# Two-layer hybrid decoder trunk: half of layer two's up weights cast one slot earlier, and a share of the weight casts moved from GpSimd to VectorE

## The chip, the cores and the metric

One Trainium2 chip, all 8 cores. Each core runs the same program on 2 of the 16 sequences; nothing is exchanged between cores. The metric is the device time of the slowest core, in microseconds (us). TensorE (PE) multiplies matrices, VectorE (DVE), ScalarE (ACT) and GpSimd (POOL) work on tiles of 128 partitions, and SyncE (SP) issues most DMAs; ACT issues the loads of x and the stores of y.

## What is computed

The reference is a two-layer trunk on x of 16 x 2048 x 1024 in fp32. Layer 0 is a recurrent block (a GeLU gate times a linear recurrence behind a short causal convolution) and layer 1 sliding-window attention of 16 heads over shared K and V; each is followed by a gated feed-forward with a causal convolution of width 3.

```python
def conv_ffn(hn, w_up, conv_w, conv_b, w_down):
    up = causal_depthwise_conv(hn @ w_up, conv_w, conv_b)
    gate, val = jnp.split(up, 2, axis=-1)
    return (jax.nn.gelu(gate) * val) @ w_down

# in reference(), per layer
h = h + recurrent_block(rms_norm(h, a_norm[i]), ...)      # layer 0
h = h + swa_layer(rms_norm(h, b_norm[j]), k_sh, v_sh, ...) # layer 1
h = h + conv_ffn(rms_norm(h, f_norm[layer]), f_w_up[layer], ...)
```

Here `w_up` is 1024 x 6144 and `w_down` 3072 x 1024 for each layer. All weights come in fp32; the kernel multiplies in bf16.

## The kernel before

**Tiles and slots.** A core's two sequences are cut into 4 stretches (t) of 512 tokens. The activations of a stretch lie in SBUF as 8 tiles of 128 channels x 512 tokens (`h`, three buffers). `schedule()` writes out one list of units, `order`, and every engine's program walks this list from the front, doing its own part of each unit. The list has 17 slots, numbered from 0. In slot k one "light" block (recurrent, `r`, or attention, `a`) of one sequence runs interleaved with the feed-forward of the other: slot 0 is the recurrent block alone; slot 1 the recurrent block of sequence 1 beside the layer-0 feed-forward of sequence 0; slot 2 attention of sequence 0 beside the layer-0 feed-forward of sequence 1; slot 3 attention of sequence 1 beside the layer-1 feed-forward of sequence 0; slot 4 begins the next t. From then on the four kinds repeat, so that slots 5, 6, 7 do the work of slots 1, 2, 3 for the next t.

**Inside a slot.** The feed-forward is 24 up steps (`up`, 16 matmuls of 512 columns each, L734; ACT and DVE do the convolution taps at L966, L1139 and L1143; `gelu` follows one to three steps later with ACT at L981 and a product on POOL at L1323), and 8 down steps (`down0` and `down`, 12 matmuls each, L749, with DVE's residual add at L1058). The light block's units stand between them. Up steps use PSUM banks 0 to 3 in pairs, down steps banks 0 to 3 or 0 and 1. In attention slots gelus of the first 16 steps come in groups of three.

**Weights.** A weight is cast when it is first used. For this `with_casts()` puts units `("wc", ...)` into the list, a few units ahead of the first use: `up` casts two up steps ahead, `down` casts at up steps 18 to 21 and then one down step ahead, `light` casts three tiles ahead. Layer 0's feed-forward weights are cast in slot 1, layer 1's in slot 3, the recurrent weights in slot 0, the attention weights around slots 1 and 2. For a `wc` unit with number k SP loads the fp32 tile into `stage[k % 3]` once cast k-3 is done (L1404), POOL casts it into the bf16 buffer that TensorE reads (L1226; L1223 where a norm's gain is multiplied in), and SP stores it to a bf16 copy in DRAM (`store_casts`, L1372). All later uses load that copy: SP's `weight()` waits for the store and for the matmuls that last read the buffer, then issues the load. The rings are 3 buffers for up weights (`wup`), 4 for halves of down weights (`wd`), 5 for light weights (`lw`). All casts count one semaphore, `w_cast`. The third `h` buffer lies over the stage buffers, so ACT's x load into it (`xload`, at the end of slot 3) waits for all casts.

**What orders the engines.** Each engine does its part of `order` strictly in turn. A cast that waits for its stage load holds up whatever POOL has behind it, a stage load that waits for cast k-3 holds up all later loads on SP.

Of the kernel before, what the change touches and what calls it, by code (L numbers as in the profile page):

```python
# [303 lines left out]
def build_program():  # L304
# [146 lines left out]
    w_cast = semaphore("w_cast")  # L451
# [183 lines left out]

    def tensor_program(pe):
# [25 lines left out]
        for u in order:  # L662
# [57 lines left out]
            elif kind == "up":  # L720
# [15 lines left out]
            elif kind in ("down0", "down"):  # L736
# [465 lines left out]
    def gpsimd_program(pool):  # L1202
        pool.wait_ge(const_in, 16 * N_CONST)
        n_rh = n_fh = n_ls = n_fs = 0
        for u in order:
# [4 lines left out]
            elif kind == "wc":  # L1210
                k = nth[u]
                ring, n, dst, out_sem, name, _, _, at, cols = tile_of(u)
                pool.wait_ge(stage_in[k % NSTAGE], 16 * (k // NSTAGE + 1))
                old = user_before(ring, n)
                if old is not None:
                    after_user(pool, old)
                stored = stores_of[(ring, n)] - 1
                if stored:
                    pool.wait_ge(out_sem, 16 * stored)
# [363 lines left out]
```

## Time and profile before

| | us |
|---|---|
| median of 3 runs | 3284.09 |
| fastest and slowest of them | 3280.87, 3739.11 |
| the profiled execution | 3285.81 |
| its span, slowest core (core 2) | 3284.1 |
| spans of all cores | 3256.4 to 3284.1 |

The profile is of one execution, on core 2. Times in it run from the first instruction. A matmul of 512 columns takes 379 ns where the granted clock is full (1.00 in the column PEclk, 2.4 GHz). Slot k is taken from the first up matmul of its feed-forward to that of the next slot: slot 1 from 195.9 us, slot 2 from 430.7, slot 3 from 612.1, slot 4 from 846.4; slots 5, 6 and 7 from 1053.6, 1248.5 and 1430.7.

### The profile page before, as it was taken

Reading aid. Unit: us, or ns where it says so; the run is one execution under the profiler, and the core shown is the slowest. Engines: PE = TensorE matmul, PEld = TensorE weight load, DVE = VectorE, ACT = ScalarE, POOL = GpSimd, SP = SyncE. Lnnn points to the kernel's source line nnn. Section 1 sums busy time; section 2 is a strip of 40 time slices with the busy share of each in tenths; the row PEclk is TensorE's granted clock in tenths of the full one; section 3 lists DMA queues with packets and bytes.
Section 4 is the critical chain, followed back from the end, with each engine's and each line's share of the span. In section 5 each row is a group of like instructions: output and inputs, shape, how many; then the busy total and the mean of one; then the engine's idle time right before and its main releaser. Section 6 shows DMA issues by size and latency. Waiting matters only on the chain.

```text
span 3284.1 us, 55976 instructions; the slowest of 8 cores (3256.4 to 3284.1 us)
## 1 busy us (share of the span) xinstructions
PE 3024.2 (92%) x14299; PEld 1346.5 (41%) x14584; DVE 2063.3 (63%) x2868; ACT 1931.7 (59%) x3920; POOL 1656.3 (50%) x1823
## 2 busy tenths in 40 slices
PE   5498989978999999999999999999999999999999
PEld 1143334433444444444444444444444444444444
DVE  4487375662875857566585875747387684747564
ACT  3456366654672746666584674767666383767643
POOL 3849655575362554535264372535436174544532
PEclk9699999988999999999999999999999999999999
DMA  8489864897455444444445444444445445334434
GB/s 255 155 283 303 287 193 137 267 311 262 152 160 186 148 145 134 133 132 158 155 167 172 151 150 140 131 132 156 143 154 179 157 142 159 129 120 139 154 123 161
DMA packets 192243, 567.68 MB, mean 173 GB/s; under 512 B 22464, under 2 KB 32576, under 8 KB 185792
## 3 DMA queue, kind: packets, MB, share of 16 engines
q1 hardware_dynamic: 182720, 530.54, 50.6%
q10 hardware_dynamic: 9216, 33.56, 2.9%
q8 instruction: 131, 2.15, 0.3%
q14 instruction: 176, 1.44, 0.2%
HBM read 494.15 MB, written 69.86 MB: 172 GB/s over the span
## 4 chain that ended last, share of the span: by engine, by line
PE 61%; DVE 14%; issue 9%; DMA 6%; ACT 5%; POOL 5%; SPq 0%; DVEq 0%; ACTq 0%; POOLq 0%; another core or an unknown queue 0%
PE psum L734 28%; PE psum L749 17%; DVE acc L1096 4%; PE psum L699 4%; PE psum L718 3%; DVE agv L1139 3%; PE psum L759 3%; DVE fxn L1066 2%; PE psum L707 2%; DVE lxn L1064 1%; PE psum L826 1%; ACT L835 1%; PE psum L810 1%; ACT ra L945 1%; DMA w_up_b<-wup 1%
## 5 line engine op out<-in xcount | busy, mean ns | idle before, releaser
L734 PE MATMUL psum<-fxn,wup 128*128 128x512 bf16 x6029 | 1397.1, 385 | 89.1 <-DVE agv L1143 33.3
L734 PEld LDWEIGHTS psum<-fxn,wup 128*128 128x128 bf16 x6144 | 603.2, 99 | 854.4 <-issue 211.1
L966 ACT ACTIVATE agv<-psum,ffnc 128x512 f32<-128x512 f32 x768 | 588.7, 783 | 416.3 <-PE psum L734 336.6
L749 PE MATMUL psum<-actb,wd 128*128 128x512 bf16 x2995 | 675.1, 380 | 10.6 <-POOL wd L1226 2.4
L1139 DVE SCALAR_TENSOR_TENSOR agv<-psum,ffnc,agv 128x511 f32<-128x511 f32 x768 | 570.7, 743 | 152.3 <-ACT tails_f L970 137.9
L1143 DVE SCALAR_TENSOR_TENSOR agv<-psum,ffnc,agv 128x510 f32<-128x510 f32 x768 | 574.8, 748 | 81.9 <-DVE agv L1139 2.7
L1323 POOL TENSOR_TENSOR actb<-agv 128x512 bf16<-128x512 f32 x384 | 503.5, 1326 | 128.3 <-ACT agv L981 80.2
L749 PEld LDWEIGHTS psum<-actb,wd 128*128 128x128 bf16 x3072 | 294.9, 98 | 367.9 <-issue 26.6
L1058 DVE TENSOR_TENSOR h<-psum,h 128x512 f32<-128x512 f32 x256 | 173.6, 688 | 424.8 <-PE psum L749 283.3
L1309 POOL TENSOR_TENSOR agv<-agv,hal 128x4 f32<-128x4 f32 x288 | 67.7, 235 | 724.7 <-DVE agv L1139 708.9
L981 ACT ACTIVATE agv<-agv 128x512 f32<-128x512 f32 x384 | 229.6, 627 | 33.8 <-POOL agv L1309 29.7
L1197 DVE TENSOR_TENSOR attT<-psum,rec 128x256 bf16<-128x256 f32 x128 | 54.4, 425 | 285.1 <-ACT rec L1040 285.1
L699 PE MATMUL psum<-lxn,lw 128*128 128x512 bf16 x696 | 173.7, 392 | 24.6 <-DMA lw<-w_gate_b 11.3
L1022 ACT ACTIVATE pT<-psum 128x512 bf16<-128x512 f32 x248 | 129.3, 601 | 100.8 <-PE psum L813 100.7
L903 ACT ACTIVATE fsq<-h 128x512 bf16<-128x512 f32 x128 | 77.7, 627 | 184.8 <-DVE h L1058 142.5
L718 PE MATMUL psum<-xo,lw 128*128 128x512 bf16 x685 | 160.5, 386 | 25.3 <-POOL xo L1291 18.4
L691 PE MATMUL psum<-lxn,lw 128*128 128x512 bf16 x696 | 167.3, 390 | 12.7 <-DVE xo L1100 8.8
L835 ACT ACT_TABLE_LOAD x115 | 147.5, 1283 | 10.0 <-DMA sk<-sinks_p 6.2
L1096 DVE SCALAR_TENSOR_TENSOR acc<-psum,recc,acc 128x511 f32<-128x511 f32 (+1 forms) x176 | 131.1, 745 | 31.9 <-ACT tails_r L918 22.7
L759 PE MATMUL psum<-lxn,lw 128*128 128x512 bf16 x552 | 134.5, 383 | 16.3 <-DVE h L1058 8.1
L1285 POOL TENSOR_TENSOR tu<-tu,s 128x512 f32<-128x512 f32 x88 | 131.2, 1514 | 13.1 <-ACT s L955 13.1
L915 ACT ACTIVATE acc<-psum,recc 128x512 f32<-128x512 f32 x88 | 68.5, 779 | 116.0 <-DVE xo L1107 78.8
(113 smaller groups left out, 3455.4 us busy)
## 6 DMA issues: line engine op xcount, KB each, us to landing
wup<-w_up_b SPq DMA_DIRECT2D x336, 512.0 KB, 3.7
wd<-w_down_b SPq DMA_DIRECT2D x224, 384.0 KB, 3.5
stage<-w_up SPq DMA_DIRECT2D x48, 1024.0 KB, 9.6
w_up_b<-wup SPq DMA_DIRECT2D x48, 512.0 KB, 10.7
stage<-w_down SPq DMA_DIRECT2D x32, 768.0 KB, 9.6
lw<-w_in_b SPq DMA_DIRECT2D x77, 256.0 KB, 3.3
lw<-w_gate_b SPq DMA_DIRECT2D x77, 256.0 KB, 4.2
lw<-w_out_b SPq DMA_DIRECT2D x56, 352.0 KB, 6.6
```

The costliest lines, as they stand in the source:

```text
L699: i = pe.matmul(bk, w[:, k, :], l_xn[:, k, :], start=k == 0, stop=k == KD - 1)
L718: i = pe.matmul(bk, w[:, k, :], xo[:, k, :], start=k == 0, stop=k == NJ - 1)
L734: i = pe.matmul(bk, w[:, k, g, :], f_xn[:, k, :], start=k == 0, stop=k == KD - 1)
L749: i = pe.matmul(ps[b], wd_s[n % NWD][:, k % (NPAIR // 2), :], actb[:, k, :], start=k == 0, stop=k == NPAIR - 1)
L759: i = pe.matmul(bk, w[:, k, :], l_xn[:, k, :], start=k == 0, stop=k == KD - 1)
L835: act.preload_act_table_set(name)
L966: act.activation(out=acc[:, g, :], in_=ps[b], func=AF.Identity, bias=ffnc[:, l, ch, 3:4], scale=ffnc[:, l, ch, 2:3]).then_inc(facc_full)
L981: act.activation(out=ag, in_=ag, func=AF.Gelu_apprx_tanh).then_inc(gelu_full)
L1096: dve.scalar_tensor_tensor(out=acc[:, 1 + i:T], in0=bk[:, 0:T - 1 - i], scalar=cw(j, 2 - i), in1=acc[:, 1 + i:T], op0=ALU.mult, op1=ALU.ad ...
L1139: dve.scalar_tensor_tensor(out=acc[:, g, 1:T], in0=ps[b][:, 0:T - 1], scalar=ffnc[:, l, ch, 1:2], in1=acc[:, g, 1:T], op0=ALU.mult, op1=AL ...
L1143: dve.scalar_tensor_tensor(out=acc[:, g, 2:T], in0=ps[b][:, 0:T - 2], scalar=ffnc[:, l, ch, 0:1], in1=acc[:, g, 2:T], op0=ALU.mult, op1=AL ...
L1323: pool.tensor_tensor(out=actb[:, c, :], in0=acc[:, 0, :], in1=acc[:, 1, :], op=ALU.mult).then_inc(actb_full)
```

## The change

Three things change in who casts what, and when.

1. The up tiles 12 to 23 of layer 1 (`PRE`) are no longer cast in slot 3. Slot 2's up steps 0, 2, 4, ... 22 each get a unit `("wc", "pre", ...)`: SP loads the fp32 tile, POOL casts it into a new buffer `bounce`, and at the next odd up step ACT (`prestore`) stores it to the bf16 copy. Cast i+1 waits until store i has landed (`pre_out`). Slot 3's up steps 12 to 23 load their weights from the copy as later slots do.
2. The casts of all down weights (32 halves, in slots 1 and 3) are done by VectorE.
3. So are the casts of the gate and output weights of slot 0 (11 tiles of `w_gate`, 11 of `w_ri`, 8 of `w_out`). `w_in` and the attention weights stay on POOL.

The semaphore `w_cast` is split in one for each casting engine. The core of the diff:

```diff
@@ with_casts @@
+    pre = [("up", 0, 1, 0, c) for c in PRE]
+    for i, u in enumerate(pre):
+        ahead.setdefault(("up", 1, 0, 0, 2 * i), []).append(("wc", "pre", u, 0))
+        ahead.setdefault(("up", 1, 0, 0, 2 * i + 1), []).insert(0, ("prestore", u))
     for l in range(2):
         for c in range(NPAIR):
+            if ("up", 0, l, 0, c) in pre:
+                continue
@@ build_program @@
+    bounce = buf("bounce", [2048], BF16)
...
+        return "dve" if u[1] == "down" or u[1] == "light" and u[2][0] in ("rgate", "rout") else "pool"
...
+    def after_cast(eng, k):
+
+        eng.wait_ge(w_cast[wc_by[k]], wc_count[k])
@@ scalar_program @@
+            elif kind == "prestore":
+                k = wc_list.index(("wc", "pre", u[1], 0))
+                _, _, src, out_sem, name, first, cols = tile_of(wc_list[k])[:7]
+                after_cast(act, k)
+                act.dma_start(out=wb[name][first:first + 128 * cols].rearrange("(p f) -> p f", p=128), in_=src).then_inc(out_sem, 16)
@@ vector_program @@
-            if kind == "lxn":
+            if kind == "wc" and wc_by[nth[u]] == "dve":
+                cast_weight(dve, u)
+            elif kind == "lxn":
@@ sync_program @@
                 if k >= NSTAGE:
-                    sp.wait_ge(w_cast, k - NSTAGE + 1)
+                    after_cast(sp, k - NSTAGE)
```

The body of `cast_weight` is what stood in `gpsimd_program` at L1213 to L1227, with the engine as an argument.

**VectorE in slot 0.** VectorE's order around the ninth conv of the recurrent block (`acc`, `xo`) and the first four gate products (`tu`), before:

```order
L1096 SCALAR_TENSOR_TENSOR acc_107<-psum,recc,acc_107 128x511
L1096 SCALAR_TENSOR_TENSOR acc_107<-psum,recc,acc_107 128x510
L1100 SCALAR_TENSOR_TENSOR xo<-psum,recc,acc_107 128x509
L1103 CAST xo<-acc_107 128x3
L1116 SCALAR_TENSOR_TENSOR tu_117<-tu_117,xo 128x512
L1116 SCALAR_TENSOR_TENSOR tu_118<-tu_118,xo 128x512
L1116 SCALAR_TENSOR_TENSOR tu_119<-tu_119,xo 128x512
L1116 SCALAR_TENSOR_TENSOR tu_120<-tu_120,xo 128x512
```

and now:

```order
L679 CAST lw_100<-stage_159 128x1024
L1149 SCALAR_TENSOR_TENSOR acc_108<-psum,recc,acc_108 128x511
L1149 SCALAR_TENSOR_TENSOR acc_108<-psum,recc,acc_108 128x510
L1153 SCALAR_TENSOR_TENSOR xo<-psum,recc,acc_108 128x509
L1156 CAST xo<-acc_108 128x3
L679 CAST lw_101<-stage_157 128x512
L679 CAST lw_102<-stage_158 128x1024
L1169 SCALAR_TENSOR_TENSOR tu_118<-tu_118,xo 128x512
L679 CAST lw_103<-stage_159 128x512
L679 CAST lw_99<-stage_157 128x1024
L1169 SCALAR_TENSOR_TENSOR tu_119<-tu_119,xo 128x512
L679 CAST lw_100<-stage_158 128x512
```

A cast stands before the conv and one to two before each gate product; before, VectorE had no weight cast. The numbers behind the names are buffer addresses in the program and shift by one.

**POOL in slot 2.** POOL's order at up steps 0 to 4 of slot 2, with casts of query weights (`lw`, with gains), the rotation of heads (`qnb`, `Kf`, `qrot`) and three gate products (`actb`), before:

```order
L1223 TENSOR_TENSOR lw_102<-stage_157,gains_s 128x1024
L1331 TENSOR_TENSOR qnb_129<-qnb_129,Ct 128x512
L1335 TENSOR_TENSOR Kf_67<-qnb_129,qsq_127 128x512
L1223 TENSOR_TENSOR lw_98<-stage_158,gains_s 128x1024
L1323 TENSOR_TENSOR actb<-agv_94 128x512
L1323 TENSOR_TENSOR actb<-agv_95 128x512
L1323 TENSOR_TENSOR actb<-agv_96 128x512
L1331 TENSOR_TENSOR qnb_132<-qnb_132,Ct 128x512
```

and now:

```order
L676 TENSOR_TENSOR lw_103<-stage_159,gains_s 128x1024
L679 CAST bounce<-stage_157 128x2048
L1369 TENSOR_TENSOR qnb_130<-qnb_130,Ct 128x512
L1373 TENSOR_TENSOR Kf_67<-qnb_130,qsq_128 128x512
L676 TENSOR_TENSOR lw_99<-stage_158,gains_s 128x1024
L1361 TENSOR_TENSOR actb<-agv_94 128x512
L1361 TENSOR_TENSOR actb<-agv_95 128x512
L1361 TENSOR_TENSOR actb<-agv_96 128x512
```

A cast of 2048 columns into `bounce` stands ahead of the rotation and ahead of the next one; all go through the one buffer.

**SP in slot 3.** SP's issues in the middle of slot 3's up steps (`stage` fp32 load, `w_up_b<-wup` store of the bf16 copy, `wup<-w_up_b` load of it), before:

```order
L1404 DMA stage_157<-w_up 128x2048
L1372 DMA w_up_b<-wup_76 128x2048
L1404 DMA stage_158<-w_up 128x2048
L1372 DMA w_up_b<-wup_77 128x2048
L1404 DMA stage_156<-w_up 128x2048
L1372 DMA w_up_b<-wup_75 128x2048
L1404 DMA stage_157<-w_up 128x2048
L1372 DMA w_up_b<-wup_76 128x2048
```

and now:

```order
L1413 DMA w_up_b<-wup_75 128x2048
L1466 DMA wup_75<-w_up_b 128x2048
L1413 DMA w_up_b<-wup_76 128x2048
L1466 DMA wup_76<-w_up_b 128x2048
L1413 DMA w_up_b<-wup_77 128x2048
L1466 DMA wup_77<-w_up_b 128x2048
L1466 DMA wup_75<-w_up_b 128x2048
L1466 DMA wup_76<-w_up_b 128x2048
L1466 DMA wup_77<-w_up_b 128x2048
```

Pairs of an fp32 load and a store have become single bf16 loads; the last stores of tiles 9 to 11 stand among the first of them.

## Rows read from the trace of the kernel before

**Rows 1.** the page's busy time and share of the span of each engine

```profile
PE 3024.2 (92%) x14299; PEld 1346.5 (41%) x14584; DVE 2063.3 (63%) x2868; ACT 1931.7 (59%) x3920; POOL 1656.3 (50%) x1823
```

**Rows 2.** windows of slot 1; slot 2's up steps; slot 3's steps 0-11, 12-23, rest

```profile
core 2: us, PE busy (x) PEld busy (x) DVE busy (x) ACT busy (x) POOL busy (x), PEclk, DMA share, GB/s
195.90:430.70 234.80, 200.64 (x877) 87.03 (x893) 150.22 (x180) 117.81 (x228) 170.75 (x123) 0.94 0.88 287
430.70:532.80 102.10, 99.07 (x442) 43.95 (x451) 80.77 (x116) 72.03 (x146) 56.59 (x46) 0.98 0.55 176
612.10:679.90 67.80, 60.08 (x252) 25.61 (x256) 46.98 (x66) 46.71 (x88) 45.52 (x33) 0.93 0.93 298
679.90:748.20 68.30, 51.23 (x192) 20.60 (x196) 37.22 (x52) 27.38 (x61) 49.06 (x34) 0.83 0.97 311
748.20:846.40 98.20, 84.02 (x458) 37.26 (x465) 36.23 (x62) 50.06 (x113) 49.87 (x61) 0.95 0.73 237
```

**Rows 3.** the same stretches of slots 5, 6 and 7

```profile
1053.60:1248.50 194.90, 188.95 (x877) 85.42 (x894) 138.84 (x182) 115.33 (x225) 96.30 (x106) 1.00 0.47 148
1248.50:1351.30 102.80, 98.04 (x447) 43.58 (x454) 80.55 (x115) 74.00 (x149) 52.61 (x63) 1.00 0.41 134
1430.70:1488.90 58.20, 55.49 (x252) 24.89 (x255) 42.24 (x62) 46.30 (x87) 26.67 (x31) 1.00 0.37 121
1488.90:1535.20 46.30, 42.76 (x194) 18.82 (x198) 38.53 (x54) 27.67 (x63) 25.94 (x33) 1.00 0.55 191
1535.20:1620.40 85.20, 83.06 (x474) 38.01 (x482) 35.30 (x62) 51.32 (x117) 36.47 (x58) 1.00 0.51 156
```

**Rows 4.** DMA issues from 612.1 to 748.2: size, median us to landing

```profile
stage<-w_up SPq DMA_DIRECT2D x20, 1024.0 KB, 11.5
w_up_b<-wup SPq DMA_DIRECT2D x23, 512.0 KB, 11.5
```

**Rows 5.** timeline, end of slot 3: x loads on ACT's queue, TensorE behind them

```profile
802.23 1.79 ACTq L869 DMA_DIRECT2D h<-x  x4
...
814.79 0.59 PE L669 MATMUL psum<-ltot_a,cmat_s 128*128 128x512 bf16 x1 [9.65 <-POOL ltot_a L1258]
```

**Rows 6.** POOL's casts over the span by form: busy, mean ns, idle before

```profile
L1226 POOL CAST wup<-stage 128x2048 bf16<-128x2048 f32 x48 | 92.2, 1926 | 43.3 <-DMA stage<-w_up 25.7 <-PE psum L734 14.0 <-DMA w_up_b<-wup 3.7
...
L1226 POOL CAST wd<-stage 128x1536 bf16<-128x1536 f32 x32 | 47.8, 1498 | 32.0 <-DMA stage<-w_down 31.9
```

**Rows 7.** VectorE's conversions (one group, then timeline), POOL's beside them

```profile
L1047 DVE CAST cmat_s<-cmatf 128x384 bf16<-128x384 f32 x1 | 0.4, 360 | 7.2 <-DMA cmatf<-cmat 7.2
...
37.12 0.94 DVE L1161 CAST posi<-zz 128x256 int32<-128x256 f32 x1
...
41.39 0.29 DVE L1161 CAST posi<-zz 128x256 int32<-128x256 f32 x1
...
36.88 1.04 POOL L1226 CAST lw<-stage 128x1024 bf16<-128x1024 f32 x1 [7.04 <-PE psum L691]
```

**Rows 8.** windows in slot 1's down steps, columns as in rows 2

```profile
346.00:371.00 25.00, 21.75 (x94) 9.30 (x94) 7.71 (x7) 8.97 (x14) 24.78 (x22) 0.95 0.74 239
371.00:400.00 29.00, 25.29 (x115) 11.23 (x117) 4.15 (x6) 1.89 (x3) 12.83 (x10) 1.00 1.00 323
```

**Rows 9.** timeline of slot 0: start, duration, engine, line, [idle before <-releaser]

```profile
129.61 1.86 PE L707 MATMUL psum<-xo,lw 128*128 128x512 bf16 x4 [14.62 <-POOL lw L1226]
...
128.18 2.99 POOL L1226 CAST lw<-stage 128x512 bf16<-128x512 f32 x2
...
142.21 3.04 POOL L1278 TENSOR_TENSOR s<-ra 128x512 f32<-128x512 f32 x3
...
118.18 6.47 DVE L1125 TENSOR_TENSOR_SCAN tu<-ra,tu 128x512 f32<-128x512 f32 x3 [8.95 <-POOL tu L1285]
...
138.25 2.22 ACT L945 ACTIVATE ra<-ra,rder 128x512 f32<-128x512 f32 x3
```

**Rows 10.** ACT's stores of y, 612 to 846

```profile
DMA to landing us min/median/max: 2.6/5.4/10.4
```

More of the change, by code:

```diff
@@ L80 @@
 NWD = 4
+PRE = range(12, 24)
 NSUM = 6
@@ L450, in build_program @@
     stage_in = [semaphore(f"stage_in{i}") for i in range(NSTAGE)]
-    w_cast = semaphore("w_cast")
+    w_cast = {by: semaphore(f"w_cast_{by}") for by in ("pool", "dve")}
     lw_out = [semaphore(f"lw_out{i}") for i in range(NW)]
@@ L573, in build_program, with by_of @@
     wc_list = [u for u in order if u[0] == "wc"]
-    wc_no = {(u[2], u[3]): n for n, u in enumerate(wc_list)}
+    wc_no = {(u[2], u[3]): n for n, u in enumerate(wc_list) if u[1] != "pre"}
+    pre_list = [u for u in wc_list if u[1] == "pre"]
+    def by_of(u):
+        return "dve" if u[1] == "down" or u[1] == "light" and u[2][0] in ("rgate", "rout") else "pool"
+    wc_by = [by_of(u) for u in wc_list]
+    wc_count = [wc_by[:n + 1].count(by) for n, by in enumerate(wc_by)]
+    def after_cast(eng, k):
+        eng.wait_ge(w_cast[wc_by[k]], wc_count[k])
     loads_of, stores_of, src_cast, last_cast = {}, {}, {}, {}
@@ L591, in build_program @@
     lay_out(wd_list, "down", NWD)
+    for n, u in enumerate(pre_list):
+        stores_of[("pre", n)] = n + 1
     def tile_of(u):
@@ L599, in tile_of @@
             return ring, n, lw[n % NW][:, 0:cols], lw_out[n % NW], name, first, cols, 0, cols
+        if ring == "pre":
+            n = pre_list.index(u)
+            return ring, n, bounce, pre_out, f"w_up{v[2]}", v[4] * 128 * 2048, 2048, 0, 2048
         n = nth[v]
@@ L609, in user_before @@
     def user_before(ring, n):
+        if ring == "pre":
+            return None
         if ring == "light":
@@ L633, in build_program, with cast_weight @@
     bank_uses = [0] * 8
+    def cast_weight(eng, u):
+        k = nth[u]
+        ring, n, dst, out_sem, name, _, _, at, cols = tile_of(u)
+        eng.wait_ge(stage_in[k % NSTAGE], 16 * (k // NSTAGE + 1))
+        old = user_before(ring, n)
+        if old is not None:
+            after_user(eng, old)
+        stored = stores_of[(ring, n)] - 1
+        if stored:
+            eng.wait_ge(out_sem, 16 * stored)
+        src = stage[k % NSTAGE][:, 0:cols]
+        if name in ("w_k", "w_v", "w_q"):
+            gain = gains[:, 3 if name == "w_q" else 2, :].unsqueeze(2).broadcast_to([128, KD, 128])
+            eng.tensor_tensor(out=dst.rearrange("p (a b) -> p a b", a=KD), in0=src.rearrange("p (a b) -> p a b", a=KD),
+                              in1=gain, op=ALU.mult).then_inc(w_cast[wc_by[k]])
+        else:
+            eng.tensor_copy(out=dst, in_=src).then_inc(w_cast[wc_by[k]])
     def tensor_program(pe):
@@ L742, in tensor_program @@
                 if ("down", n) in src_cast:
-                    pe.wait_ge(w_cast, src_cast[("down", n)] + 1)
+                    after_cast(pe, src_cast[("down", n)])
                 else:
@@ L864, in scalar_program @@
                 if b == NH_BUF - 1 and n == 0:
-                    act.wait_ge(w_cast, len(wc_list))
+                    for by in ("pool", "dve"):
+                        act.wait_ge(w_cast[by], wc_by.count(by))
                 if n > 0:
@@ L1209, in gpsimd_program @@
                 pool.memset(St, 0.0).then_inc(rope_set)
[L1210 to L1219, printed above, removed]
-                src = stage[k % NSTAGE][:, 0:cols]
-                if name in ("w_k", "w_v", "w_q"):
-                    gain = gains[:, 3 if name == "w_q" else 2, :].unsqueeze(2).broadcast_to([128, KD, 128])
-                    pool.tensor_tensor(out=dst.rearrange("p (a b) -> p a b", a=KD), in0=src.rearrange("p (a b) -> p a b", a=KD),
-                                       in1=gain, op=ALU.mult).then_inc(w_cast)
-                else:
-                    pool.tensor_copy(out=dst, in_=src).then_inc(w_cast)
+            elif kind == "wc" and wc_by[nth[u]] == "pool":
+                cast_weight(pool, u)
             elif kind == "rhalo":
```

10 lines of the change are left out of this document (7 added, 3 removed).

## The prediction

> **What bounds the kernel now.** I read the page's busy shares first, then windows by stage, then the waits inside the poor stages. Over the span TensorE is busy 92% [rows 1], so only stretches where it isn't can give anything back. The windows show where they are: I set each slot in which feed-forward weights are used first beside the later slot that does the same work from stored bf16 weights, slot 1 beside 5, the up steps of slot 2 beside those of 6, slot 3 beside 7, the last in three parts, up steps 0 to 11, up steps 12 to 23, and the rest [rows 2 and 3]. Slot 1 takes 234.8 us against 194.9, 39.9 over. Slot 2's up steps take 102.1 against 102.8, nothing over. Slot 3 takes 67.8+68.3+98.2 against 58.2+46.3+85.2, 44.6 over, 22.0 of them in up steps 12 to 23. The last columns tell why: DMA is busy for 0.88 to 0.97 of the time at 287 to 311 GB/s in slot 1 and in the up steps of slot 3, against 0.37 to 0.55 at 121 to 191 in the later slots. TensorE's granted clock is 0.83 of full in slot 3's steps 12 to 23, where its work comes in pieces (51.2 us busy in 68.3), and 1.00 in slot 7.
>
> So slots 1 and 3 are bound by DMA (fp32 in, bf16 out), while slot 2 between them keeps it busy for 0.55 of the up steps.
>
> **Part 1: twelve up tiles of layer 1 move from slot 3 to slot 2.** A tile is a 1,024 KB load and a 512 KB store [rows 4], 1.57 MB; twelve are 18.9 MB.
>
> Slot 3 gives up 18.9 MB and reads 12 x 0.52 = 6.3 MB back. Steps 12 to 23 moved 68.3 us x 311 GB/s = 21.2 MB; 8.6 MB stay, over 46.3 us 187 GB/s, which is the rate of slot 7's steps 12 to 23 (191) [rows 2, 3]. I take the whole difference, -22.0 us. Steps 0 to 11 still cast their own tiles, so 9.6 us over stay. The down casts stay, and so does the wait of 9.65 us for the next x behind them: its loads are issued at 802.23, when ACT comes to them [rows 5]. Ends: -15 if the bf16 reads queue behind the loads of down weights, -25 if the down steps gain from a start without backlog.
>
> Slot 2's up steps move 102.1 us x 176 GB/s = 18.0 MB; with the new 18.9 it is 36.9 MB, 361 GB/s in the old time. Saturated stretches made 311 [rows 2] and 323 [rows 8]: 118.6 or 114.2 us, +16.5 or +12. The down steps' DMA has room, but a tile can't slip far: there are three stage buffers and one bounce buffer, and POOL and ACT meet casts and stores in their own order. I take +14. Ends: 0 (all hidden) and +58 (the bounce loop below). POOL gets 12 x 1.93 = 23 us more beside TensorE [rows 6], having been busy 56.6 of 102.1: covered, unless it stands waiting with gate products behind it.
>
> The Trainium skill, "DMA: Bandwidth & Descriptors", section Specifications, states about 358 GB/s from HBM per core; the windows here stay at 323 or less. By it slot 2's up steps would need 103 us, and the term would be near +1 instead of +14, the first rival below.
>
> **Part 2: VectorE casts all down weights.** 32 casts of 1536 columns leave POOL, where one took 1,498 ns [rows 6]. VectorE's own fp32-to-bf16 cast of 384 columns took 360 ns, and a conversion of 256 took 290 [rows 7]: 0.55 ns a column, so about 1.0 us for 1536. In slot 1, at 346 to 371 us, POOL was busy 24.78 of 25 while DMA ran at 239 GB/s, and right after it at 323 [rows 8]. With the casts off POOL the stage buffers come free in time: 25 us x (323-239) GB/s = 2.1 MB, at 323, -6.5 us. In slot 3's down steps DMA bounds casts and all, 0. Ends: -12 and +16: POOL's down casts waited 31.9 us for their loads [rows 6], and this standing idle now happens on VectorE, with the conv taps of up steps 18 to 21 and the residual adds behind it, for whose PSUM banks TensorE waits; half of it passed on is +16. For cover speaks that a bank has at least one other between its uses, and a down cast stands a down step ahead of its use.
>
> **Part 3: VectorE casts the gate and output weights of slot 0.** 30 casts: 11 gate tiles (1024 columns), 11 of `w_ri` (512 to 1024), 8 output (1408). Three effects [rows 9]. TensorE's wait of 14.62 us up to 129.61 ended with POOL's casts at 128.18, behind the state copies and products of three scans. On VectorE the casts stand right behind these scans, which ended at 118.18 + 6.47 = 124.65; with a 512-column cast of 0.43 that is 125.1, -4.5. POOL's squares at 142.21 came behind its third output cast, though ACT's first exponential (of three in 2.22 from 138.25) was ready at 139.0: -3.2. Against it, three 1024-column casts (0.71 each) now stand before the seventh, eighth and ninth conv, which TensorE's gate products need; charged in full, +2.1. Together -5.6; ends -10 and +8.
>
> What could cost here and in part 2 is a clash of the two engines. VectorE's conversion at 37.12 took 0.94 us while a POOL cast ran from 36.88 for 1.04; the same one at 41.39 took 0.29 [rows 7]. So a VectorE cast may start a POOL operation late (1 to 2 us), and a POOL operation likewise.
>
> The Trainium skill, "SBUF — State Buffer", section "SBUF: two separate sides", calls this an exclusive lock, held for a whole operation by either engine; the trace agrees as far as the conversion of 37.12 ends just after the cast. By that rule each of the 62 casts also stops POOL, which is relieved only of the difference of 1.50 and 1.0 us: parts 2 and 3 would bring about a third, -4 instead of -12, between the forecast and the rival of a blocked VectorE.
>
> **Sum.** -22.0 + 14 - 6.5 - 5.6 = -20. Slots 4 to 16 don't change. The profiled execution took 3285.8 us, 3284.1 of them span: 3265.8. It lies 1.7 us above the median of the runs shown, so for a median 3264.
>
> **Rivals.**
>
> *Slot 2 hides everything.* For: DMA is busy 0.55 there. Against: 361 GB/s needed, 323 seen. -22.0-6.5-5.6 = -34: 3250.
>
> *The bounce buffer's loop sets slot 2's pace (slower than before).* Cast i+1 on POOL waits until store i has landed, and store i is issued on ACT only behind cast i and one up step later. The period is at least the landing + 1.93 cast + 0.35 issue, eleven times from step 0 to 22; now these 22 steps take 22 x 4.25 = 94 us. In slot 3 ACT's 512 KB stores landed in 2.6 to 10.4 us, 5.4 in the middle [rows 10], SP's of the same size in 11.5 [rows 4]. At 5.4 the loop takes 84 us and decides nothing; at 10.4 it is 139, +46; at 11.5 151, +58. It outweighs all gains from a landing of 9.3 us on. With 10.4: -34+46 = +12: 3296. For: slot 2 will be as saturated as the stretch with 11.5. Against: ACT's queue is its own, and most of its stores landed sooner.
>
> *Blocked VectorE.* Waits for stage loads and for POOL reach TensorE in slots 0 and 1: +16 for -6.5, +5 for -5.6: -22+14+16+5 = +13: 3297. For: the 31.9 us and the 0.94 against 0.29. Against: VectorE is busy only 150 of 235 us in slot 1.
>
> *Bytes only move.* Slot 2 grows by what slot 3 loses, and who casts changes nothing: 3284. For: the total rises by 6.3 MB. Against: slot 2 has DMA time to spare.
>
> **Chances.** Forecast 0.48; hidden 0.2; bounce loop 0.12; blocked VectorE 0.1; bytes only move 0.1. The forecast's own range is 3252 to 3276; reaching to the others, 3243 to 3296. No case comes near 2% (66 us), about what a measurement of this kernel can tell from no change; all that slots 1 and 3 are over is 84.5. Faster by over 2%: 0.03; slower: 0.02.
>
> **What would show it.** Right: slot 3's steps 12 to 23 in about 46 us at a granted clock near 1 and DMA near 190 GB/s; slot 2's up steps in 114 to 119 us at over 300 GB/s; DMA at 300 or more right from the start of slot 1's down steps; slot 0's long wait near 10 us. Wrong: TensorE idle in slot 2 behind POOL casts that wait for stores of the bounce buffer (the loop); VectorE casts of over 2 us or with waits for stage loads, with ACT and TensorE waiting after them (blocked); slot 2's up steps still in 102 us (hidden).

## The result and the profile after

The changed kernel takes 3286.57 us (median of 20 runs), the kernel before 3283.99 (20 runs); the ratio is 1.002 with a 95% interval of 1.0013 to 1.0027. That is 4 to 9 us slower by the ratio, where 20 us less were forecast. The time lies inside the wide range of 3243 to 3296, but above the forecast's own range of 3252 to 3276, and on the wrong side of the kernel before. In some executions the cores of one die show a lower granted clock and the time is some per cent longer; ratios and stage times here are of the others (of e4's profiled execution cores 0 to 3, of e7 three executions of six, of e11 one of two).

The page of the changed kernel (its slowest core is core 5, with a span of 3282.3 us), its busy times, which answer to [rows 1]:

```profile
PE 3032.9 (92%) x14584; PEld 1344.5 (41%) x14584; DVE 2116.6 (64%) x2930; ACT 1931.9 (59%) x3920; POOL 1588.4 (48%) x1761
```

POOL lost 68 us of work and VectorE gained 53, as intended, and the total doesn't show it. So the place of the loss has to be found by stages. The windows of the changed kernel, columns as in [rows 2]: slot 1; slot 2's up steps 0 to 11 and 12 to 23; slot 3's up steps 0 to 11, 12 to 23, and the rest; then the two stretches of [rows 8]:

```profile
199.00:439.50 240.50, 206.04 (x895) 88.69 (x894) 166.37 (x195) 118.62 (x228) 152.58 (x108) 0.92 0.88 283
...
439.50:517.70 78.20, 62.97 (x255) 26.43 (x256) 41.93 (x59) 44.59 (x83) 42.60 (x32) 0.87 0.78 256
517.70:568.90 51.20, 44.40 (x198) 18.87 (x196) 35.23 (x51) 26.15 (x60) 33.38 (x25) 0.98 0.90 310
...
649.40:711.40 62.00, 57.26 (x257) 24.93 (x256) 44.63 (x63) 46.38 (x87) 43.41 (x31) 0.98 0.82 280
711.40:760.60 49.20, 44.19 (x196) 19.12 (x196) 42.21 (x59) 27.92 (x63) 23.29 (x20) 0.97 0.81 266
760.60:860.90 100.30, 85.25 (x466) 37.50 (x465) 47.85 (x74) 49.76 (x113) 34.42 (x49) 0.95 0.67 219
...
346.00:371.00 25.00, 24.95 (x105) 10.66 (x103) 19.02 (x18) 11.84 (x19) 19.06 (x16) 0.91 0.74 229
371.00:400.00 29.00, 23.52 (x108) 10.48 (x109) 10.91 (x14) 1.89 (x3) 6.29 (x5) 1.00 0.99 317
```

Slot 3's steps 12 to 23 take 49.2 us on this core (core 2 before: 68.3) at a granted clock of 0.97 (0.83 before). Slot 2's up steps take 129.4 us against 102.1. The surprise is in how: steps 12 to 23 are nearly saturated (0.90, 310 GB/s), but steps 0 to 11, which lost the most, run DMA only 0.78 of the time at 256 GB/s. Something other than the rate of DMA holds them.

One core starts a slot some us earlier or later than another, so from here on a stage is the mean over the eight cores, from the start of the first weight load on TensorE of an up step 0, an up step 12 or the first down step, to that of the next. "Rest" is the down steps with what lies between the slots. All in us; for e4 of cores 0 to 3.

| kernel | slot 0 | slot 1: 0-11, 12-23, rest | slot 2: 0-11, 12-23, rest | slot 3: 0-11, 12-23, rest | slot 4 | slots 5 on | span |
|---|---|---|---|---|---|---|---|
| before | 200.0 | 71.9, 73.2, 87.5 | 60.2, 42.3, 79.4 | 64.5, 67.7, 99.0 | 203.3 | 2221.6 | 3270.6 |
| after | 194.0 | 71.9, 78.7, 88.7 | 76.3, 51.5, 82.2 | 62.6, 46.6, 99.3 | 202.0 | 2219.6 | 3273.4 |
| e1_pre_only | 199.9 | 69.9, 72.6, 91.5 | 76.8, 51.7, 80.7 | 61.8, 46.8, 98.5 | 202.5 | 2218.8 | 3271.5 |
| e2_pre_and_slot0 | 194.6 | 72.7, 72.2, 93.2 | 77.3, 51.7, 81.8 | 61.6, 47.2, 99.6 | 202.5 | 2218.8 | 3273.2 |
| e3_two_bounce | 193.4 | 73.2, 78.8, 88.7 | 76.4, 49.1, 79.4 | 61.7, 48.0, 98.4 | 202.7 | 2219.3 | 3269.3 |
| e4_late_stage_load | 193.6 | 72.0, 78.8, 84.8 | 78.0, 55.9, 80.1 | 62.4, 47.4, 99.5 | 202.8 | 2219.1 | 3274.4 |
| e5_other_places | 193.9 | 73.2, 77.9, 83.9 | 59.6, 45.8, 96.7 | 61.4, 47.0, 98.5 | 203.2 | 2219.0 | 3260.1 |
| e6_split_down | 193.2 | 72.2, 72.1, 88.4 | 78.0, 52.0, 81.8 | 61.8, 47.1, 98.2 | 202.7 | 2218.6 | 3265.9 |
| e7_places_split_two | 193.4 | 73.8, 72.3, 84.3 | 59.4, 46.4, 81.4 | 61.8, 47.8, 98.8 | 202.3 | 2219.3 | 3240.8 |
| e8_no_bounce_store | 193.6 | 72.3, 78.7, 87.9 | 72.7, 43.2, 79.3 | 63.5, 71.6, 99.0 | 202.2 | 2219.5 | 3283.5 |
| e9_own_stage_act_loads | 193.7 | 73.6, 78.3, 86.9 | 69.5, 65.7, 82.3 | 61.7, 46.4, 98.7 | 202.6 | 2219.6 | 3278.8 |
| e10_places_again | 194.5 | 72.3, 72.0, 84.1 | 60.3, 45.8, 82.1 | 61.9, 47.2, 99.0 | 203.1 | 2220.0 | 3242.4 |
| e11_no_store_own_stage | 194.0 | 73.6, 78.6, 86.9 | 59.5, 54.9, 79.6 | 63.8, 72.5, 99.1 | 203.0 | 2218.9 | 3284.4 |

Slot 4 and all behind it hold the same instructions in every kernel; they agree within 1.3 and 3.0 us, which says how much a difference of two such means is worth (in the short stages without casts, slot 2's 42.3 or 79.3, it is far less). Slot 1's steps 0 to 11, whose order no edit touches either, read 69.9 to 73.8, so a difference of 2 or 3 us in slot 1 alone shows little; the step from 72.0-73.2 to 77.9-78.8 in its steps 12 to 23 is well above that. From before to after: slot 0 -6.0, slot 1 +6.7, slot 2 +28.1, slot 3 -22.7, together +6.1, and the ratio of 1.002 is +6.6.

**What TensorE waits for in slot 2.** The waits of the changed kernel from 439.5 to 568.9 (engine, line and tile that waited, for whom; us in total, times, longest):

```profile
PE psum L779 <- DMA wup<-w_up_b: 24.1, 6, 7.3
ACT agv L1017 <- POOL bounce L679: 20.8, 5, 5.4
POOL bounce L679 <- DMA w_up_b<-bounce: 19.4, 7, 9.4
```

The three lines are three different limits: late up weights, ScalarE standing at a store's place until the cast is done, and the one bounce buffer. The first is the largest and isn't explained by a rate of 256 GB/s: in the mean of the cores these twelve steps move 20.2 MB, which at 311 GB/s would take 65 us (an estimate), 5 more than before and not 16. SyncE's queue in the same stretch (start, duration, line, transfer):

```profile
461.59 0.33 SPq L1445 DMA_DIRECT2D stage<-w_o  x1
462.35 0.32 SPq L1413 DMA_DIRECT2D w_q_b<-lw  x1
472.08 0.33 SPq L1445 DMA_DIRECT2D stage<-w_up  x1
472.50 0.64 SPq L1413 DMA_DIRECT2D w_q_b<-lw  x1
473.34 0.35 SPq L1466 DMA_DIRECT2D wup<-w_up_b  x1
473.91 0.73 SPq L1445 DMA_DIRECT2D stage<-w_o  x1
474.83 0.46 SPq L1466 DMA_DIRECT2D wup<-w_up_b  x1
```

And POOL and TensorE beside it:

```profile
463.96 3.72 POOL L1361 TENSOR_TENSOR actb<-agv 128x512 bf16<-128x512 f32 x3 [2.46 <-ACT agv L1032]
467.64 1.16 POOL L1369 TENSOR_TENSOR qnb<-qnb,Ct 128x512 bf16<-128x512 bf16 x1
469.00 1.15 POOL L1373 TENSOR_TENSOR qrot<-qnb,qsq 128x512 bf16<-128x512 bf16 x1 [0.20 <-POOL qnb L1369]
470.11 1.89 POOL L676 TENSOR_TENSOR lw<-stage,gains_s 128x1024 bf16<-128x1024 f32 x1
...
482.41 6.56 PE L779 MATMUL psum<-fxn,wup 128*128 128x512 bf16 x16 [7.29 <-DMA wup<-w_up_b]
```

SyncE issues nothing from 462.67 to 472.08. Its next item is a stage load, the stage buffer comes free with POOL's cast of a `w_q` tile, and that one ends at 472.00, behind gate products and rotary steps. Only then do the bf16 up weights behind it in SyncE's order go out, at 473.34, and TensorE waits 7.29 us for them. In the first half of slot 2 attention weights (three tiles each of `w_q` and `w_o`) are cast for the first time too, through the same three stage buffers; eleven casts fall in these twelve steps on POOL instead of six, so the cast three before stands about three up steps back in POOL's order and no longer six, while SyncE works up to three steps ahead of TensorE. The forecast had seen bytes and the bounce buffer, not this.

**What VectorE waits for in slot 1.** The changed kernel's waits from 199 to 439.5, one line, and then its VectorE and TensorE near the last up step:

```profile
DVE wd L679 <- DMA stage<-w_down: 16.9, 8, 4.6
```

```profile
322.79 1.85 DVE L679 CAST wd<-stage 128x1536 bf16<-128x1536 f32 x1 [3.26 <-DMA stage<-w_down]
...
341.23 0.96 DVE L679 CAST wd<-stage 128x1536 bf16<-128x1536 f32 x1 [4.56 <-DMA stage<-w_down]
...
343.85 3.73 PE L779 MATMUL psum<-fxn,wup 128*128 128x512 bf16 x11 [3.54 <-DVE agv L1196]
```

The cast stands 4.56 us at its load, the conv taps are behind it, and TensorE waits 3.54 us for them. In the mean of the eight cores TensorE's waits for these taps in steps 12 to 23 come to 4.9 us; in the kernel before there are none.

### The profile page after: what moved, and what is told of

Same layout as the page of the kernel before. It is cut to its first block, busy times and chain, and to the rows that moved or that the text cites. A ratio compares the mean times of both kernels' runs of the same rounds, so it can differ in the third digit from the quotient of the medians.

```text
span 3282.3 us, 56285 instructions; the slowest of 8 cores (3267.7 to 3282.3 us)
## 1 busy us (share of the span) xinstructions
PE 3032.9 (92%) x14584; PEld 1344.5 (41%) x14584; DVE 2116.6 (64%) x2930; ACT 1931.9 (59%) x3920; POOL 1588.4 (48%) x1761
## 4 chain that ended last, share of the span: by engine, by line
PE 60%; DVE 15%; issue 9%; DMA 6%; ACT 5%; POOL 4%; SPq 0%; DVEq 0%; ACTq 0%; POOLq 0%
PE psum L779 27%; PE psum L794 17%; DVE acc L1149 4%; PE psum L763 4%; PE psum L744 3%; DVE agv L1192 3%; PE psum L804 2%; DVE fxn L1117 2%; PE psum L752 2%; DMA wup<-w_up_b 1%; DVE lxn L1115 1%; PE psum L871 1%; DMA w_up_b<-bounce 1%; ACT L880 1%; PE psum L855 1%
## 5 line engine op out<-in xcount | busy, mean ns | idle before, releaser
L1385 POOL TENSOR_SCALAR_AFFINE_SELECT pT<-pT 128x512 bf16<-128x512 bf16 x120 | 74.5, 642 | 135.7 <-ACT pT L1073 135.7
```

## The experiments

Theory A: slot 2 lost its time to the order of the work (the stage ring on SyncE, then the bounce buffer). Rival A: to bytes alone, at 311 to 323 GB/s. Theory B: slot 1 lost to VectorE's casts among the last up steps. Rival B: VectorE isn't the cause.

**e1 and e2: the parts one by one.** e1 keeps every cast on GpSimd, e2 keeps the down casts there.

```diff
-        return "dve" if u[1] == "down" or u[1] == "light" and u[2][0] in ("rgate", "rout") else "pool"
# e1
+        return "pool"
# e2
+        return "dve" if u[1] == "light" and u[2][0] in ("rgate", "rout") else "pool"
```

> Part 1 alone: the twelve up tiles go through the bounce buffer in slot 2, every cast stays on GpSimd. Theory (three parts with effects of their own): slot 0 200 us and slot 1 233 us as in the kernel before (not 194 and 239), slot 2 up steps 102 -> 127 and slot 3 steps 12 to 23 67.7 -> 46.6, together 5 us over the kernel before, about 3289. Rival (slot 1 is longer in the changed kernel for another reason than VectorE's down casts, such as the order of the loads on SyncE): slot 1 stays at 239.

> Parts 1 and 2: VectorE casts the first-slot gate and output weights, the down weights stay on GpSimd. Theory (VectorE's down casts among the last up steps stop the taps behind them): slot 0 194 us, slot 1 back at 233 us, slots 2 and 3 as in the changed kernel; 6.7 us under the changed kernel, about 3280. Rival as told before the trace (GpSimd is the limit of slot 1's down steps): slot 1 as in the kernel before, that is also 233, and the changed kernel's 239 would be run noise, so no difference between this one and the changed kernel.

Measured: e1 has a ratio of 1.0028 to the kernel before (0.9995 to 1.006), e2 0.9996 (0.9962 to 1.0031); the intervals don't part them, the stages do. Slot 0 is 199.9 with e1 and 194.6 with e2, so 5.3 of its 6 us come from part 3; 2.8 of them are lost again in slot 1's steps 0 to 11 (69.9 and 72.7), which is within the spread of that stage. Slot 1's steps 12 to 23 are 72.6 and 72.2 with both, 78.7 in the changed kernel: theory B. Slot 1 as a whole, expected at 233 in both, takes 234.0 with e1 but 238.1 with e2, so the saving of 6.7 us expected of e2 isn't there. What neither theory said: slot 1's rest is 91.5 and 93.2 with GpSimd's casts, 4.0 and 5.7 over the kernel before, though slot 1 itself has the same casts as there. So part 1 takes something from the end of slot 1 too, and VectorE's down casts had given 2.8 to 4.5 of it back.

**e3: a second bounce buffer.** It lies where the second K and V buffers are, which are first written in slot 6.

```diff
-            return ring, n, bounce, pre_out, f"w_up{v[2]}", v[4] * 128 * 2048, 2048, 0, 2048
+            return ring, n, bounce[n % NBNC], pre_out[n % NBNC], f"w_up{v[2]}", v[4] * 128 * 2048, 2048, 0, 2048
...
-        stores_of[("pre", n)] = n + 1
+        stores_of[("pre", n)] = n // NBNC + 1
```

> The changed kernel with a second bounce buffer (in the place of the second K and V buffers, which are first written in slot 6), so that cast i waits for store i-2. Theory (the loop cast, store, cast through one buffer, and SyncE's next stage load behind it, sets slot 2's pace): slot 2's up steps fall from 127.8 us to between 110 and 118, the total by 10 to 16 us, to about 3274. Rival (bytes alone: 3.25 MB more in the same steps): no change, 127 us and 3287.

Measured: ratio 0.9997 (0.9965 to 1.003). The up steps take 125.5 us, not 110 to 118: no change in steps 0 to 11, -2.4 in 12 to 23, -2.8 in the rest. The loop of the one buffer is worth 5 us in all, and what it leaves of steps 12 to 23 is saturated. Windows of e3, core 5, both halves:

```profile
434.10:507.10 73.00, 60.20 (x255) 25.88 (x256) 42.58 (x61) 44.47 (x83) 42.59 (x32) 0.91 0.83 273
507.10:556.20 49.10, 43.27 (x199) 18.68 (x197) 37.68 (x53) 28.24 (x63) 34.15 (x25) 1.00 0.98 322
```

**e4: the stage loads of the twelve tiles two up steps later on SyncE.**

```diff
-        for u in order:
+        sp_order = [u for u in order if u[:2] != ("wc", "pre")]
+        for i, u in enumerate(pre_list):
+            sp_order.insert(sp_order.index(("up", 1, 0, 0, min(2 * i + 2, NPAIR - 1))), u)
+        for u in sp_order:
```

> The changed kernel with each of the twelve stage loads issued by SyncE two up steps later in its order, one bounce buffer as before. Theory (SyncE stands at a stage load until cast k-3 is done and holds the up weight loads behind it): TensorE's waits for up weights in slot 2 (24 us) fall to under 12, slot 2's up steps from 127.8 to about 117 us. Rival (the loop of the one buffer or the bytes, not SyncE's order): no change or some us more, since the casts then also wait for later stage loads.

Measured: ratio 1.0015 (0.9984 to 1.0047). The up steps don't fall: 133.9 against 127.6 on the same four cores, so by the time the rival was right. But slot 1's rest falls from 88.7 to 84.8. That is where e1's puzzle comes from: in the changed kernel the first tile's stage load stands ahead of slot 2's first up weights, and waits for the cast three before it, of an attention weight. The kernel before and the changed kernel, TensorE's first work in slot 2 (on the eight cores the wait is 1.3 to 2.9 us before, 4.3 to 7.6 in the changed kernel, 1.2 to 3.1 in e4):

```profile
430.78 5.75 PE L734 MATMUL psum<-fxn,wup 128*128 128x512 bf16 x16 [2.60 <-DMA wup<-w_up_b]
...
439.51 5.83 PE L779 MATMUL psum<-fxn,wup 128*128 128x512 bf16 x16 [6.89 <-DMA wup<-w_up_b]
```

In the up steps one half of the theory came true: TensorE's waits for up weights fall from 19.9 to 10.0 us (mean of the four cores; under 12 was expected), so what SyncE has ahead of these loads does hold them. The time doesn't follow, since the delayed loads made the casts late instead: POOL waits 29 us for them in steps 0 to 11, ScalarE stands at the stores' places behind the casts, and TensorE's waits for VectorE's taps in steps 12 to 23 grow from 5.6 to 11.9 us. What the ring costs this run doesn't show.

**e8: the bounce stores left out.** The twelve tiles are loaded and cast in slot 2, but what is cast is thrown away; slot 3 casts and stores them itself.

```diff
-        ahead.setdefault(("up", 1, 0, 0, 2 * i + 1), []).insert(0, ("prestore", u))
...
-            if ("up", 0, l, 0, c) in pre:
-                continue
...
-        stored = stores_of[(ring, n)] - 1
+        stored = 0 if ring == "pre" else stores_of[(ring, n)] - 1
```

> The changed kernel in which the bounce stores are left out: in slot 2 the twelve tiles are loaded and cast as there but not stored, and no cast waits for a store; slot 3 casts and stores them itself, as in the kernel before. Theory (in steps 0 to 11 SyncE is held at stage loads by GpSimd's place in its order, with the up weight loads behind it; in steps 12 to 23 the bytes bound): steps 0 to 11 stay at 72 to 76 us, steps 12 to 23 fall from 51.5 to 43 to 45. Rival one (bytes everywhere: 6.3 MB more instead of 9.4 in each half): steps 0 to 11 near 62 us. Rival two (the one buffer's loop): both halves near the kernel before, 62 and 43.

Measured: ratio 1.0052 (1.0032 to 1.0071). Steps 0 to 11 take 72.7 us, steps 12 to 23 43.2. A third of the new bytes is gone and no cast waits for a store: in the second half that removes nearly all of the loss (51.5 to 43.2, before 42.3), in the first only 3.6 of 16.1 us. e8, core 1, both halves, then SyncE's and POOL's rows and TensorE's wait:

```profile
434.80:507.90 73.10, 61.40 (x254) 26.33 (x255) 41.61 (x59) 44.28 (x83) 42.66 (x32) 0.88 0.70 237
507.90:551.00 43.10, 42.80 (x198) 18.85 (x196) 36.56 (x53) 27.99 (x63) 34.06 (x25) 1.00 0.85 297
```

```profile
456.70 0.32 SPq L1412 DMA_DIRECT2D w_q_b<-lw  x1
466.27 0.33 SPq L1446 DMA_DIRECT2D stage<-w_up  x1
466.69 0.38 SPq L1412 DMA_DIRECT2D w_q_b<-lw  x1
467.27 0.32 SPq L1467 DMA_DIRECT2D wup<-w_up_b  x1
...
464.30 1.90 POOL L675 TENSOR_TENSOR lw<-stage,gains_s 128x1024 bf16<-128x1024 f32 x1
...
483.95 3.72 POOL L1360 TENSOR_TENSOR actb<-agv 128x512 bf16<-128x512 f32 x3 [9.03 <-ACT agv L1031]
...
474.80 6.08 PE L778 MATMUL psum<-fxn,wup 128*128 128x512 bf16 x16 [8.50 <-DMA wup<-w_up_b]
```

With DMA busy 0.70 of the time, SyncE again stands from 457.02 to 466.27 until a cast ends at 466.20, and TensorE waits 8.50 us. And there is a circle in it: POOL then waits 9.03 us for ScalarE, which had to wait for TensorE's late up step, and the casts behind it, which SyncE needs, are late in turn.

**e9: a stage buffer of their own, loads issued by ScalarE** right behind each store; one bounce buffer, same bytes.

```diff
+    pre_stage = buf("pre_stage", [2048], F32)
...
                 act.dma_start(out=wb[name][first:first + 128 * cols].rearrange("(p f) -> p f", p=128), in_=src).then_inc(out_sem, 16)
+                n = pre_list.index(wc_list[k]) + 1
+                if n < len(pre_list):
...
+                    first = pre_list[n][2][4] * 128 * 2048
+                    act.dma_start(out=pre_stage, in_=wf[name].rearrange("r c -> (r c)")[first:first + 128 * 2048].rearrange("(p f) -> p f", p=128)).then_inc(pre_in, 16)
```

> The changed kernel with the same places and one bounce buffer, but the twelve f32 tiles have a stage buffer of their own, and ScalarE issues the next one's load right after it issued a store; SyncE neither issues nor waits for them (but the first). Same bytes, same casts, same stores. Theory (in steps 0 to 11 of slot 2 SyncE is held at the shared stage ring by GpSimd's casts): slot 1's rest 88.7 -> 85 us, slot 2 steps 0 to 11 fall from 76.3 to 62 to 67 us, steps 12 to 23 stay at 48 to 52, total some 12 to 15 us less, about 3273. Rival (the bytes and their landing times, whoever issues them): steps 0 to 11 stay at 72 to 77 us.

Measured: ratio 1.0048 (1.0032 to 1.0064). Steps 0 to 11 fall to 69.5 us, short of the 62 to 67 expected; steps 12 to 23 grow to 65.7. The edit made a new chain in the place of the old hold: store, load, landing, cast, one tile after the other, with ScalarE's evictions standing behind it. TensorE's waits for up weights in steps 0 to 11 do fall, from 18.9 to 5.4 us (mean of eight cores), with every store in place and one tile's load fewer in these steps; in steps 12 to 23 TensorE then waits 18 us for VectorE's taps, behind ScalarE. The total, expected 12 to 15 us under the changed kernel, is above it. So the hold on SyncE shows here too, but not what it costs, and this led to e11.

**e11: the same without ScalarE.** As e8 (no stores), own stage buffer, SyncE issues each load two up steps later, when the cast before it is done.

```diff
+                if u[1] == "pre":
+                    n = pre_list.index(u)
+                    if n > 0:
+                        after_cast(sp, wc_list.index(("wc", "pre", pre_list[n - 1][2], 0)))
+                    sp.dma_start(out=pre_stage, in_=src).then_inc(pre_in, 16)
+                    continue
```

> As e8_no_bounce_store (no bounce stores, slot 3 casts and stores the tiles itself), but the twelve f32 tiles have a stage buffer of their own, and SyncE issues each load two up steps later in its order, when the cast before it is done; nothing on ScalarE, same bytes as in e8_no_bounce_store. Theory (the shared ring of three stage buffers holds SyncE in steps 0 to 11 of slot 2): these steps fall from 72.7 us to between 61 and 66, TensorE's waits for up weights there from 18.5 us to under 8; steps 12 to 23 stay at 43 to 46. Rival (the loads' bytes and landing times beside the attention weights): steps 0 to 11 stay at 70 us or more.

Measured: 3291.86 us, a single execution. Steps 0 to 11 take 59.5 us, as in the kernel before (60.2), although on core 1 five of the tiles are loaded and four cast in them (six and five in e8, in 14 us more); TensorE's waits for up weights there are 4.5 us (18.5 in e8). e11, core 1, both halves:

```profile
435.10:494.50 59.40, 57.19 (x255) 25.21 (x255) 41.67 (x59) 44.58 (x84) 41.54 (x32) 0.97 0.78 277
494.50:547.50 53.00, 44.46 (x196) 18.81 (x196) 38.43 (x55) 27.38 (x63) 36.08 (x27) 0.97 0.68 249
```

DMA moves 277 GB/s there against 237 in e8, in 59 us instead of 73. The rival (bytes and landing times) expected 70 or more. So most of the 13 us between e8 and e11 are SyncE's hold at the shared ring (loads that only come later in SyncE's order didn't shorten these steps, e4); one tile's load, 1.05 MB, also slipped out of these steps, which at 277 GB/s is 4 us at most. The second half missed its 43 to 46 by 9 us, because a single buffer lets no load start until its cast is done (TensorE's waits for up weights are 8.9 us there, 0.5 in e8), and the two halves together (114.4) are only 1.5 us under e8's (115.9). The ring's hold can be taken away, but not with one buffer.

**e6: VectorE's down casts split.** The four half tiles cast among the last up steps go to GpSimd.

```diff
-        return "dve" if u[1] == "down" or u[1] == "light" and u[2][0] in ("rgate", "rout") else "pool"
+        return "dve" if u[1] == "down" and u[2][4] > 1 or u[1] == "light" and u[2][0] in ("rgate", "rout") else "pool"
```

> The changed kernel with the four half tiles of down weights that are cast among the last up steps of a first-sequence slot on GpSimd, the other down weights on VectorE. Theory (VectorE's casts there wait for their stage loads with the taps behind them): slot 1 steps 12 to 23 fall from 78.7 to 72.5 us and its down steps stay at 88.7, 6 us less in all. Rival (the down steps were only shorter with VectorE because work had moved ahead of them): down steps back at 91 to 93 us, sum as in the kernel with GpSimd's casts.

Measured: ratio 1.0009 (0.9998 to 1.002). Steps 12 to 23 fall from 78.7 to 72.1 and the rest stays at 88.4, and TensorE's waits for the taps in these steps, 4.9 us in the changed kernel, are gone: theory B, by its numbers.

**e5 and e7: other places.** e5 casts none of the tiles in slot 2's first half:

```diff
+PRE_AT = [(("up", c), ("up", c + 1)) for c in (12, 15, 18, 21)] + [(("down0", m), ("down", m)) for m in range(8)]
```

e7 has these places, e6's split and e3's second bounce buffer.

> The changed kernel with the twelve tiles cast and stored elsewhere in slot 2: four at up steps 12, 15, 18 and 21, eight at the eight down steps, none in the first half, where the attention weights are cast too. Theory (what slot 2 paid is where the casts stood: in the first half they share three stage buffers with the attention weights' casts, and the first stood ahead of the slot's first up weights on SyncE): slot 1's rest 88.7 -> 85 us, slot 2's up steps 127.8 -> 103 to 110, its down steps 79 to 84, slot 3 as in the changed kernel; some 25 us under the changed kernel, 3255 to 3265. Rival (the same bytes and casts cost as much wherever they stand in the slot): slot 2 stays near 208 us and the total near 3285.

> Both edits, and two bounce buffers: the tiles at up steps 12 to 21 and at the down steps, the four half tiles on GpSimd. If the two are of their own: slot 0 194, slot 1 229, slot 2 184, slot 3 208; about 30 us under the changed kernel, 3255, and faster than the kernel before. Rival: the casts in the down steps of slot 2 hold back the attention's masks on GpSimd, slot 2's down steps grow from 79 to 90 us, and the total stays near 3270.

Measured: e5 has a ratio of 0.9991 (0.9976 to 1.0006), which is some 10 us under the changed kernel by the two ratios, where 25 were expected; e7 0.9948 (0.9883 to 1.0013, from three executions). In e5 slot 1's rest falls to 83.9 and the up steps to 105.4, as expected, but the down steps, 79.4 in the kernel before, take 96.7 instead of 79 to 84. e5's waits there, core 0, 540 to 640:

```profile
POOL bounce L681 <- DMA w_up_b<-bounce: 24.2, 7, 13.9
ACT lsq L943 <- POOL bounce L681: 24.0, 5, 9.8
```

One cast and one store in each down step is more than the one buffer carries: POOL stands at the buffer, and ScalarE at the store's place behind it. With the second buffer (e7) they take 81.4. e6 left slot 2 as it was, so nearly all of the 15 us are the buffer's. The bounce loop that was a rival of the forecast is real; it decides only where the tiles stand this close.

**e10: e7's kernel once more, for its time.**

> The kernel of e7_places_split_two once more, for its time: by its profile 30 us less than the kernel before in the mean over cores (3240.8 against 3270.6), so a ratio of 0.991, 3249 to 3253. Rival: its profiled execution was a lucky one, and the ratio is above 0.995.

Measured: 3248.76 us, ratio 0.9926 (0.9912 to 0.9939), 20 to 29 us under the kernel before; the rival is out. Slot 2's down steps and what follows them in the changed kernel (core 5), then e10's windows of slot 2 (core 4), in three parts:

```profile
568.90:649.40 80.50, 76.22 (x459) 35.17 (x458) 30.79 (x49) 47.51 (x106) 41.01 (x48) 1.00 0.53 169
...
421.90:483.50 61.60, 58.62 (x250) 25.45 (x256) 43.16 (x62) 44.66 (x84) 33.66 (x28) 0.94 0.62 202
483.50:529.50 46.00, 42.57 (x193) 18.78 (x198) 38.22 (x55) 27.32 (x63) 30.49 (x24) 1.00 0.84 286
529.50:610.80 81.30, 75.28 (x451) 35.03 (x458) 29.39 (x47) 46.45 (x104) 54.56 (x55) 1.00 0.92 307
```

The down steps now run DMA 0.92 of the time at 307 GB/s (0.53 and 169 in the changed kernel), with TensorE's granted clock at 1.00. They had the room, and the changed kernel had left it unused.

## Why the prediction was wrong, point by point

- *Slot 3, -22.0.* The size was right: steps 12 to 23 went from 67.7 to 46.6, -21.1, the slot -22.7. The figure taken over from slot 7 (46.3) was the right floor. The bytes were placed wrongly: the sign named was DMA near 190 GB/s, and on core 5 it is 266. By the means of the cores 12.9 MB stay in these steps, not 8.6, because part of the tiles' transfers had run ahead of them (steps 0 to 11 lost 2.7 MB, the rest of the slot 1.1). At a DMA share of 0.82 that no longer binds, so the time came out all the same, in part by luck.
- *Slot 0, -5.6.* The size was about right: -6.0, and e1 against e2 puts 5.3 of it on part 3 (2.5 with slot 1's steps 0 to 11 counted in). The terms can be read on core 5, which has both traces: the long wait starts 2.0 us later (forecast +2.1), is 3.4 shorter (-4.5), and from its end to the first output matmul of the block, where POOL's squares stand, it is 3.2 less (-3.2). Slot 0 as a whole is only 1.0 shorter on this core; the -6.0 is of the mean. The wait in the changed kernel, 14.61 before:

```profile
130.20 1.86 PE L752 MATMUL psum<-xo,lw 128*128 128x512 bf16 x4 [11.23 <-ACT gg L980]
```

- *Slot 2, +14.* This is the step that failed by size: +28.1. Its reasoning (bytes at 311 to 323 GB/s) holds for steps 12 to 23: +9.2 there, at 310 GB/s, 322 with two buffers, and 43.2 us without the stores. In steps 0 to 11 the loss was 16.1; e8 puts 3.6 of it on the stores, and e11, without the stores, 9 to 13 on SyncE, held at the shared stage ring (with the stores some 11, by the estimate of 65 us for the bytes). The prediction had written "a tile can't slip far: there are three stage buffers" and went on to POOL and ScalarE; it didn't follow what else stands on SyncE behind a stage load, and didn't count the attention weights' casts in the same half. Working from the up steps as one window of 102.1 us hid that the two halves differ; the bytes in it (36.9 MB forecast, 35.9 moved) were right. The Trainium skill, "DMA: Bandwidth & Descriptors", section Specifications, with about 358 GB/s, would have given +1; where DMA was busy for 0.96 to 0.99 of e3's steps 12 to 23, it moved 322 to 345 GB/s by core, so 311 to 323 wasn't a ceiling either.
- *Slot 1, -6.5.* This step failed too, with the wrong sign: +6.7. Two costs were missed or priced at little. VectorE's first four down casts cost 6.6 us in steps 12 to 23 (e6), the mechanism of the rival of a blocked VectorE, which had been priced at +16 on half of the 31.9 us and given 0.1. And the first stage load of part 1 stands ahead of slot 2's first up weights, 4 to 5.7 us in slot 1's rest (e1, e2; gone in e4 and e5): a cost of part 1 outside slot 2. A gain was there, but smaller: with VectorE casting all down weights but the first four halves the rest is 88.4 against 91.5 and 93.2 (e6; e1 and e2), and in e10, where neither cost is left, 84.1 against 87.5. What TensorE waited for POOL's down casts in the rest, 2.4 us in the kernel before, 3.3 in e1 and none in the changed kernel (means of the cores), is about the size of it. The sign named, DMA at 300 GB/s from the start of the down steps, isn't there: 229 in the first window of [rows 8], with nearly 2 MB more moved ahead of it, in steps 12 to 23 (means of the cores).
- *Sum.* With the measured sizes: -22.7 - 6.0 + 28.1 + 6.7 = +6 for -20. Slot 2 is 14 of the 26 us between them, slot 1 is 13.
- *The rivals.* The bounce loop came true in small (5 us, e3) and in full only in e5. For the stop of GpSimd by VectorE, the cast at 322.79 took 1.85 us beside a gate product of POOL that ended at 323.82, against 0.96 at 341.23, so VectorE waited for POOL. The other way round little is seen: POOL gave up 16 casts of 1.50 us in slot 1, 24 us, and its busy time fell by 18 (170.75 on core 2 to 152.58 on core 5), by the rule's reading only by the 8 us of difference between the two engines' casts. So the reading that parts 2 and 3 bring only a third, which the prediction drew from the Trainium skill, "SBUF — State Buffer", section "SBUF: two separate sides", isn't what decided here: slot 0 gave about its 6 us, and slot 1 lost by waits.
- *What would show it.* The signs named for the blocked VectorE (casts with waits for stage loads, TensorE after them) are there, though no cast took over 2 us. For slot 2 the sign named was over 300 GB/s; 256 in the first half was the number that pointed elsewhere.

Open: what the ring costs exactly with the stores in place, since e11 leaves them out and e9 changed ScalarE's order as well. With the hold gone the second half grew, so that both halves together gained only 1.5 us (e11 against e8): nothing here shows that freeing SyncE alone would make slot 2 faster. A fourth shared stage buffer wasn't tried.

## What to carry to other kernels

A transfer moved into a stage with idle DMA costs by what stands behind it in its queue, not by its bytes alone: for each added load, follow the engine that issues it, ask for which cast it waits, where that engine then is in its own order, and what critical load is next in line. Put it into the stage where nothing else uses the same ring (here the down steps, which took eight tiles for 2 to 3 us; the next attention weights are cast behind them), with two buffers where a cast and a store come in every step. And a cast given to another engine should not stand, with a wait for its load, ahead of that engine's evictions.

## What the runs showed of the hardware that was not expected

A 1536-column conversion from fp32 to bf16 took 0.96 us on VectorE alone against 1.50 on POOL [rows 6], but 1.18 in the mean of the 16 in slot 1, up to 1.87 beside POOL's operations. With fp32 loads, bf16 loads and stores mixed on two engines' queues, all cores at once, full DMA is no fixed rate: the same twelve steps of e3 ran at 322 GB/s and a share of 0.98 on core 5, at 345 and 0.98 on core 7, and e10's down steps at 0.90 to 0.92 with 303 to 314.
